# Two transformer blocks on one NeuronCore: in the down projections, modulation tiles in other rounds, GpSimd's transfers a round later, right sums and last norm sums in another order

## The diff under test

Four things are edited, all in the down projections.

1. `ADA_DOWN`: the number of modulation tiles behind each round. Layer 0: 2, 2, 1, 2, 1, 2, 1, 1, 1, **1, 2**, 1 becomes 2, 2, 1, 2, 1, 2, 1, 1, 1, **2, 1**, 1. Layer 1: 1, **1**, 1, **1, 2**, 2, 1, 1, 1, **1, 1**, 0 becomes 1, **2**, 1, **2, 0**, 2, 1, 1, 1, **2, 0**, 0. The totals stay 17 and 13. The tiles of round 11 (one in layer 0) move ahead of that round's wait for the last products.
2. `ffn_pool`: behind the left sums of round `it` GpSimd waits for and issues by the tiles of round `it - 2` instead of `it - 1`.
3. `ffn_down_dve`: the four right sums for part 2 all come behind round 4, where two of them came behind round 5.
4. `ffn_down_pe`: the sums of tile 6 and of its square move ahead of the last step of round 11.

```diff
-ADA_DOWN = [[range(N_ADA[0] + 44 + a, N_ADA[0] + 44 + b) for a, b in ((0, 2), (2, 4), ...
+DOWN_TILES = ((2, 2, 1, 2, 1, 2, 1, 1, 1, 2, 1, 1), (1, 2, 1, 2, 0, 2, 1, 1, 1, 2, 0, 0))
+ADA_DOWN = [[range(N_ADA[0] + at + sum(sizes[:it]), N_ADA[0] + at + sum(sizes[:it + 1])) for it in range(len(sizes))] for at, sizes in zip((44, 83), DOWN_TILES)]
...
-        issued(ADA_UP[l][FT - 1].stop if it == 0 else ADA_DOWN[l][it - 1].stop)
+        issued(ADA_UP[l][FT - 1].stop if it < 2 else ADA_DOWN[l][it - 2].stop)
...
                 for j in range(2):
                     pe.matmul(k.ps[:, DOWN_SQUARE, :], ones, sq[:, j, :], start=(j == 0), stop=False)
+                pe.wait_ge(*k.when("down tile", l, 6))
+                pe.matmul(k.ps[:, DOWN_MEAN, :], ones, k.R[:, 6, :], start=False, stop=False)
+                pe.wait_ge(*k.when(st, "square", 6))
+                pe.matmul(k.ps[:, DOWN_SQUARE, :], ones, sq[:, 6, :], start=False, stop=False)
...
-    for n in (6, 7):
-        pe.wait_ge(*k.when("down tile", l, n))
...
+    pe.wait_ge(*k.when("down tile", l, 7))
+    pe.matmul(k.ps[:, DOWN_MEAN, :], ones, k.R[:, 7, :], start=False, stop=True).then_inc(*k.says(PE, st, "sum"))
+    pe.wait_ge(*k.when(st, "square", 7))
+    pe.matmul(k.ps[:, DOWN_SQUARE, :], ones, sq[:, 7, :], start=False, stop=True).then_inc(*k.says(PE, st, "variance"))
...
+    for j in tiles:
+        ada_tile_dve(k, j)
     v.wait_ge(*k.when("down products", l, it, 3))
...
     for it in range(ND):
-        down_evac_dve(k, l, it, squares_joined if it == ND - 1 else None)
+        if it < ND - 1:
+            down_evac_dve(k, l, it)
+        else:
+            down_evac_dve(k, l, it, squares_joined, ADA_DOWN[l][it])
         if it < 4:
             down_right_dve(k, l, 1, it)
         elif it == 4:
-            for j in range(2):
-                down_right_dve(k, l, 2, j)
-        elif it == 5:
-            for j in range(2, 4):
+            for j in range(4):
                 down_right_dve(k, l, 2, j)
...
-        for j in ADA_DOWN[l][it]:
-            ada_tile_dve(k, j)
+        if it < ND - 1:
+            for j in ADA_DOWN[l][it]:
+                ada_tile_dve(k, j)
```

More of the change, by code:

```diff
@@ L333 @@
           [range(N_ADA[0] + 61 + n, N_ADA[0] + 62 + n) for n in range(FT)]]
-ADA_DOWN = [[range(N_ADA[0] + 44 + a, N_ADA[0] + 44 + b) for a, b in ((0, 2), (2, 4), (4, 5), (5, 7), (7, 8), (8, 10), (10, 11), (11, 12), (12, 13), (13, 14), (14, 16), (16, 17))],
-            [range(N_ADA[0] + 83 + a, N_ADA[0] + 83 + b) for a, b in ((0, 1), (1, 2), (2, 3), (3, 4), (4, 6), (6, 8), (8, 9), (9, 10), (10, 11), (11, 12), (12, 13), (13, 13))]]
+DOWN_TILES = ((2, 2, 1, 2, 1, 2, 1, 1, 1, 2, 1, 1), (1, 2, 1, 2, 0, 2, 1, 1, 1, 2, 0, 0))
+ADA_DOWN = [[range(N_ADA[0] + at + sum(sizes[:it]), N_ADA[0] + at + sum(sizes[:it + 1])) for it in range(len(sizes))] for at, sizes in zip((44, 83), DOWN_TILES)]
 def ada_home(j):
@@ L952, in down_act, with down_evac_dve @@
         a.activation(sq[:, n, :], R[:, n, :], ACT.Square).then_inc(*k.says(ACTE, st, "square", n))
-def down_evac_dve(k, l, it, middle=None):
+def down_evac_dve(k, l, it, middle=None, tiles=()):
     v, gate, (h, q) = k.nc.vector, k.MOD[l][:, 40:48, 0], DOWN[it]
```

## The computation

```python
for l in range(DEPTH):                                   # DEPTH = 2
    mod = c_act @ ada_w[l] + ada_b[l]                    # 6 x 1024 modulation values
    sh1, sc1, g1, sh2, sc2, g2 = split(mod, 6)
    ...
    h = x * (1.0 + sc2) + sh2
    u, v = split(h @ w_up[l], 2)                         # 1024 -> 2 x 2816
    y = (silu(causal_conv3(u)) * v) @ w_down[l]          # 2816 -> 1024
    x = layer_norm(ALPHA * x + g2 * y, ln_g[l, 1], ln_b[l, 1])
```

## The kernel as it stood

| | |
|---|---|
| median of 3 runs | 2388.96 us (2387.75 to 2388.97) |
| the profiled execution | 2395.28 us, span 2394.0 us |
| granted TensorE clock, mean | 0.982 |
| PE busy | 2285.5 us, 95% of the span |
| DVE busy | 1744.9 us, 73% |
| ACT busy | 642.3 us, 27% |
| POOL busy | 235.9 us, 10% |
| layer 0's down projection, PE | 599.0 to 744.5 us |
| layer 1's down projection, PE | 1068.8 to 1215.6 us |

### One profiled run, no edit

The page is one execution under the profiler, slowest core; times in us unless marked ns, Lnnn a source line. Parts: engine busy times, 40 slices in busy tenths (PEclk is TensorE's granted clock), DMA queues, the critical chain, the costliest instruction groups (busy, mean ns, idle before and its releaser), DMA issues.

```text
span 2394.0 us, 39726 instructions
## 1 busy us (share of the span) xinstructions
PE 2285.5 (95%) x16994; PEld 1702.9 (71%) x16994; DVE 1744.9 (73%) x2945; ACT 642.3 (27%) x1322; POOL 235.9 (10%) x261
## 2 busy tenths in 40 slices
PE   7999989999997999999999999999999998999998
PEld 3586558888884688888755676766757754768974
DVE  3886477887799888878956979798898225767553
ACT  1314341111002311111033345544554412111111
POOL 2000000211441002014500000000000000000000
PEclk9999999999998999999999999999999898999999
DMA  8232435554532233443313010010000031221102
GB/s 343 74 120 97 141 108 171 172 173 159 184 125 87 71 132 123 141 139 129 128 48 137 21 38 24 20 37 22 21 36 3 20 121 70 88 71 53 36 18 105
DMA packets 43904, 227.91 MB, mean 95 GB/s; under 512 B 4753, under 2 KB 6929, under 8 KB 27601
## 3 DMA queue, kind: packets, MB, share of 16 engines
q1 hardware_dynamic: 23136, 140.56, 16.4%
q0 software_dynamic: 20016, 82.72, 10.3%
q10 hardware_dynamic: 576, 2.11, 0.3%
HBM read 219.07 MB, written 6.29 MB: 94 GB/s over the span
## 4 chain that ended last, share of the span: by engine, by line
PE 85%; DVE 10%; ACT 2%; issue 1%; DMA 1%; POOL 0%; ACTq 0%; DVEq 0%; POOLq 0%
PE ps L692 21%; PE ps L2349 10%; PE ps L914 7%; PE ps L3430 6%; PE ps L2127 3%; PE ps L1048 3%; PE ps L464 2%; PE ps L1747 2%; PE ps L2368 2%; PE ps L3684 2%; PE ps L3881 2%; PE ps L2359 2%; PE ps L3538 2%; PE ps L2761 1%; PE ps L3075 1%
## 5 line engine op out<-in xcount | busy, mean ns | idle before, releaser
L2349 PE MATMUL ps<-H,ring 128*128 128x256 f32 (+1 forms) x832 | 271.8, 487 | 5.4 <-ACT LW L2568 2.6
L692 PE MATMUL ps<-right_sums,left_sums 128*128 128x256 f32 x1056 | 242.8, 379 | 2.7 <-DVE left_sums L672 2.7
L2349 PEld LDWEIGHTS ps<-H,ring 128*128 128x128 f32 x832 | 157.1, 190 | 114.2 <-issue 93.4
L692 PEld LDWEIGHTS ps<-right_sums,left_sums 128*128 128x128 f32 x1056 | 200.5, 190 | 30.6 <-DVE left_sums L672 3.5
L692 PE MATMUL ps<-H,ring 128*128 128x256 f32 x704 | 164.6, 385 | 11.3 <-ACT H L635 11.3
L914 PE MATMUL ps<-G,ring 128*128 128x256 f32 x704 | 159.8, 379 | 0.0
L692 PEld LDWEIGHTS ps<-H,ring 128*128 128x128 f32 x704 | 134.8, 193 | 33.9 <-issue 11.5
L914 PEld LDWEIGHTS ps<-G,ring 128*128 128x128 f32 x704 | 133.8, 190 | 18.2
L384 POOL DMA_DIRECT2D ada_late<-ada_rest x104 | 55.9, 538 | 688.3 <-DVE mod L364 375.8
L759 ACT ACTIVATE C<-U,params_sb 128x512 f32<-128x512 f32 x44 | 35.8, 814 | 314.9 <-DVE U L784 314.9
L692 PE MATMUL ps<-H,left_sums 128*128 128x256 f32 x352 | 87.0, 388 | 0.0
(11 more groups left out here) (660 smaller groups left out, 4991.8 us busy)
## 6 DMA issues: line engine op xcount, KB each, us to landing
ada_late<-ada_rest POOLq DMA_DIRECT2D x104, 512.0 KB, 3.7
ring<-w_up SPq DMA_DIRECT2D x44, 1024.0 KB, 4.8
ring<-w_down SPq DMA_DIRECT2D x16, 1024.0 KB, 4.8
ring<-ev_in SPq DMA_DIRECT2D x15, 1024.0 KB, 4.8
ring<-od_in SPq DMA_DIRECT2D x15, 1024.0 KB, 4.9
ada_early<-ada_rest POOLq DMA_DIRECT2D x24, 512.0 KB, 4.7
ada_first_sb<-ada_first SPq DMA_DIRECT2D x7, 1024.0 KB, 16.5
ring<-ab_in SPq DMA_DIRECT2D x7, 1024.0 KB, 6.3
```

The costliest lines, as they stand in the source:

```text
L692: return pe.matmul(product(k, n, j), lhsT[:, i, :], rhs[:, i, :], start=(i == 0), stop=(i == 3))
L2349: mm = pe.matmul(k.ps[:, bank + b, 0:tn], wv[:, kk, (i % 2) * P:(i % 2 + 1) * P], k.H[:, kk, t0:t0 + tn], start=(kk == 0), stop=(kk == DT ...
```

## On the chip

New time over old: 1.0036, so close to no change.

The changed kernel takes 2398.93 us, the median of 6 runs (2394.46 to 2399.97). Beside it the kernel before took 2388.36 (6 runs, 2387.09 to 2391.28). The ratio over all runs is 1.0036, with a 95% interval of 1.0025 to 1.0047: 8.6 us slower (6.0 to 11.2), where 6 slower was forecast. The two medians alone differ by 10.6. When the same kernel was run again (the last experiment), it stood at 1.0046, 1.0029 to 1.0063.

The account below looks back on a forecast made before the run. VectorE was taken as the nearer limit in the down projections. Terms 7c - 11.4 + 0.3 + 8c - 17.4 + 1.7 = 15c - 26.8 gave, with c (loss per left-sum block) 2.2, +6.2 us on 2388.96: 2395, range 2384 to 2401.

Parts of the forecast that it names:

- What bounds: Down projections: TensorE and VectorE both near their limit, VectorE's closer; TensorE's waits for VectorE or GpSimd some 12 us.
- c: VectorE's loss per block of left sums after the change: taken as 2.2 us, between ends of 1.15 and 2.77.
- 7c - 11.4: Layer 0: shift of VectorE's arrival at the joined squares, seven blocks at c less 8.0 and 3.4 us.
- 8c - 17.4: Layer 1: shift of VectorE's arrival at the joined squares, eight blocks at c less 9.5 and 7.9 us.
- The waits that go: Down projections: TensorE's waits for left sums (1.7 and 1.4 us) and for right sums (1.1 and 2.6) disappear.
- The norm sums: Two sums of 0.86 us ahead of round 11's last step: +1.7 us in layer 1, net +0.3 in layer 0.
- The term of L592: Layer 0's end: L592 starts 1.6 us behind L981's start instead of 3.06, so 1.4 earlier.
- The sum: Both down projections with the norm sums: 15c - 26.8, which at c of 2.2 is +6.2 us.
- B: Rival: stalls simply go, c near 1.15, TensorE bounds again; -4.8 us, 2384; chance 0.20.
- C: Rival: GpSimd's blocks keep meeting the evacuation; c 1.6 to 2.0, 2386 to 2392 us; chance 0.24.
- D: Rival: VectorE's lag also stalls round 8 on round 6's evacuation; c from 2.6 in layer 1, 2401 to 2405; chance 0.14.

Follow-up runs that it names:

- e5: Changed kernel, but GpSimd holds each block of left sums until the tiles two rounds back are done: 2385.26 us against 2388.61 before, ratio 0.9987.
- e7: Changed kernel, but GpSimd writes constants (memsets) instead of the left sums, for time only: 2376.91 us against 2388.61 before, ratio 0.9955.
- f3: The changed kernel once more, nothing else altered: 2401.43 us against 2389.77 before, ratio 1.0046.
- e4: Kernel before, with only the four right sums for part 2 put behind round 4: 2387.37 us against 2387.71, ratio 0.9995.
- e8: Kernel before, with tile table, round 11's tile and right sums as changed, without norm sums or GpSimd's edit: 2388.49 us against 2388.61, ratio 0.9998.
- e2: Changed kernel without GpSimd's edit, its transfers as before: 2388.91 us against 2387.71 before, ratio 1.0002.
- e3: Kernel before, with only the sums of tile 6 and its square ahead of round 11's last step: 2392.23 us against 2387.71, ratio 1.0017.
- e1: Kernel before, with only GpSimd's waits for and issue of modulation transfers a round later: 2395.31 us against 2387.71, ratio 1.0030.
- f1: The held kernel e5, with tile 6's norm sums left as in the kernel before: 2385.70 us against 2389.77 before, ratio 0.9982.

## Review

### Why the prediction was right, and where it was off

**What bounds.** Right. VectorE was the nearer limit; without its idle time it is the bound, and each wait that grew names it, but for the one for `ev_in`.

**c, the loss of a block.** Forecast 2.2. Layer 0's joined squares started at 743.90 instead of 739.73, in a part that had itself begun 0.9 later: 3.2 later. By 7c - 11.4 that is c = 2.1. In layer 1 they started 5.68 later, in a part that began 5.83 later (1074.65 against 1068.82): -0.15, and by 8c - 17.4 c = 2.16. The groups of layer 0 give 2.0 to 2.2 by another way. e5 and e7 show that this term hangs on what GpSimd's reads meet: it goes when the blocks are held, and when they read nothing. But c is not one number. In f3's layer 1 the joined squares started at 1221.16 in a part that began at 1074.18, 4.96 us later than before, and the same working gives c = 2.8.

**The waits that go.** Right, and worth less than they looked: e4 and e8 take the right-sum waits away and gain nothing. As long as the blocks are held, the left sums' waits grow by what the right sums' waits gave. In the sum both went together, so the error did not show.

**The norm sums.** Layer 1: forecast +1.7, measured +1.8 behind the joined squares. Layer 0: forecast +0.3, measured +1.3. The term of L592 held: it started 1.77 behind L982 where 1.6 was forecast and 3.06 stood before. What I had not priced is the clock. In e2, where nothing is waited for there and L911 took 1.88, the stretch from the joined squares to L1902's place is 15.95 us; the kernel before's 17.37, less the 1.79 that its L911 took longer, is 15.58. At the same clock it is thus +0.4, near the +0.3. In the changed kernel TensorE had waited 3.82 us, and L911 and the sum behind it ran at the lower level:

```profile
743.50:749.00 5.50, 5.10 (x6) 2.18 (x7) 5.01 (x8) 3.82 (x9) 0.09 (x1) 0.50 0.11 42
```

L913 took 1.89 there and 1.10 in layer 1.

**The sum.** Forecast +6.2, in the two profiles +6.2 (4.5 + 1.7). The closeness is partly luck: c was a little below 2.2 in both layers (about -1.1 in all), and layer 0's tail a microsecond above. The second profile, f3's, has +4.8 and +7.5, together +12.3, twice the forecast. By the timed runs it is +8.6, and +11 the second time (10.6 and 11.7 by the medians), above the forecast; 2398.93 lies inside the range, whose end of 2401 the second median just passes. Two things point beyond the sum. The profile before had the half clock behind both of its waits for the joined squares (L911 took 3.67 and 3.64 us). In layer 0 e3 and e4, with the same wait of 2.5, took 1.98; so some executions of the kernel before may be 1.7 us shorter than the one I compared with. In layer 1, behind a wait of 2.7, L911 took 3.13 to 3.64 in the kernel before, e1, e3 and e4, so nothing of the kind is seen there. All four of the changed kernel's took 3.78. And f3's layer 1 shows a second wait, 5.8 us with its clock. How often either comes cannot be told from one or two profiles a kernel, so how the timed +8.6 to +11 divides beyond the sum is only argued.

**The rivals.** B (the stalls simply go) is excluded by the tiles at 1631 and 1847 ns. C (GpSimd is not freed) is excluded by 11 blocks of 11 that start on landing.

D said that VectorE's lag would reach TensorE at a second place, from c = 2.6 in layer 1. It did, and elsewhere than I had looked. With c at 2.1 and 2.2 TensorE waits 1.6 us for VectorE's L1811 in layer 0 (2.5 in the second profile) and 1.4 for L1006 in layer 1's round 8. In the second profile layer 1 has c = 2.8, above D's point, and a wait of 4.0 for round 4's right sum; its two parts are 12.3 longer, the low end of D's +12 to +15. Round 8's wait for round 6's evacuation never shows. My argument against D was VectorE's slack in rounds 1 to 3. In the first 62 to 66 us of layer 1's part VectorE waited 7.8 us for the down products before and 2.5 and 3.0 in the two profiles after: the two tiles moved there and the longer instructions spent the slack. Which of them spent how much is not separated; layer 0's wait for L1811 needs no new table, since e1 has it with 1.3. The step that failed is thus D's place, and that only c above 2.6 would bring a second wait; and a single c for both layers hid that one layer of one execution can pass it.

### What to carry to other kernels

Before a wait is removed, ask beside what the released work will then run: here the wait held GpSimd's reads beside VectorE instructions of which most take an operand from PSUM, and without it they met those with two operands in SBUF, at about twice the price (2.0 to 2.2 us a block instead of 1.1 to 1.2). If the transfers are to be moved without that, hold the block by a wait of its own. And when two engines are both near their limit, a wait that is taken away tends to come back under the other engine's name, so judge an edit by the length of the part, never by the wait that has gone; and two profiles of one kernel show how far one alone can be trusted.

### What the runs showed of the hardware that I had not expected

- The custom instruction that multiplies and sums up a tile (L361, L364) meets GpSimd's reads like any two-tensor instruction: 1.28 us alone, up to 1.85 on the average of ten. Small ones are hit hardest for their size: L966 went from 0.48 to 1.48. L492, which reads one small tensor, took 1.23 us in the changed kernel instead of 0.17 and ended at 702.6, when GpSimd's L837 did. So one SBUF input was no safeguard there, unlike what the prediction says of it.
- Behind the same wait of 2.5 us TensorE's next products ran at the full clock in two executions and at half in one: L911 took 1.98 us in e3 and e4 and 3.67 in the kernel before. Behind every longer one (2.7 to 6.8 us) it took 3.13 to 3.78. In e5 and f1, which do not wait there, it took 1.88 in both layers.
- The half-clock stretch in the second block is in 6 of 13 profiled executions with 17.1 us, in 2 with 10.2, and in 5 not at all. The rest of the program takes 1164.8 to 1166.6 us without it, 1167.5 and 1172.0 with the short one, and 1170.0 to 1173.1 with the long one but for f1's 1166.4, so it is not the only thing that moves the rest, and the 7 us above remain an estimate. Of the changed kernel it was 1164.8 without and 1172.5 with. TensorE was busy for 9.90 of 10 us inside it, so no pause stands there. What sets it off stays open.
